# Norms by column chunks, and a leaner woven stream, in a two-block transformer kernel

**Trace summary.** How to read it: one execution, slowest core, us unless ns; L and a number is a source line. 1 busy time by engine, 2 the same in 40 slices (tenths; PEclk the granted TensorE clock), 3 DMA queues, 4 the chain that set the end, 5 groups by cost and what they waited for, 6 DMA issues and landing times.

```text
span 2937.3 us, 35056 instructions
## 1 busy us (share of the span) xinstructions
PE 2713.9 (92%) x12877; PEld 2259.9 (77%) x12877; DVE 1958.7 (67%) x2076; ACT 1231.9 (42%) x1281; POOL 65.6 (2%) x36
## 2 busy tenths in 40 slices
PE   1499999999699999999987999999989999999997
PEld 1387978788578888888875788888868888888886
DVE  6769788788666666666656556555556777666666
ACT  1145252454344444444434454444444444444443
POOL 0000000112000000000000000000000000000000
PEclk8699999999899999999998999999999999999999
DMA  8676656556466666666644545766545656666664
GB/s 342 247 245 198 221 202 227 186 173 228 159 229 220 216 204 218 215 206 215 216 147 130 157 140 165 217 198 192 190 139 184 193 177 195 190 188 190 186 189 147
DMA packets 268972, 578.53 MB, mean 197 GB/s; under 512 B 19640, under 2 KB 20560, under 8 KB 263376
## 3 DMA queue, kind: packets, MB, share of 16 engines
q1 hardware_dynamic: 268880, 577.27, 61.1%
HBM read 575.11 MB, written 2.10 MB: 197 GB/s over the span
## 4 chain that ended last, share of the span: by engine, by line
PE 84%; DVE 10%; ACT 2%; DMA 2%; issue 1%; SPq 0%; DVEq 0%; POOL 0%; ACTq 0%; POOLq 0%
PE bank L422 25%; PE bank L427 25%; PE bank L423 25%; PE bank L660 5%; DVE acc L1693 3%; PE bank L657 2%; DVE w_lo L412 2%; DVE gd_t L1895 1%; ACT junk L1143 1%; DVE op_a_lo L1594 1%; DMA early<-in_w_ada 1%; PE bank L1015 0%; DMA ada_raw<-in_w_ada 0%; DVE acc_w L1625 0%; DMA raw<-in_w_ff 0%
## 5 line engine op out<-in xcount | busy, mean ns | idle before, releaser
L412 DVE TENSOR_TENSOR w_lo<-raw,w_hi 128x1024 fp32r<-128x1024 f32 x880 | 1076.2, 1229 | 676.9 <-ACT w_hi L407 675.1
L407 ACT ACTIVATE w_hi<-raw 128x1024 fp32r<-128x1024 f32 x880 | 930.9, 1059 | 1240.1 <-PE bank L427 1107.2
L422 PE MATMUL bank<-w_hi,op_a_hi 128*128 128x512 f32 x2272 | 902.6, 397 | 10.1 <-DVE op_a_lo L1594 4.4
L423 PE MATMUL bank<-w_hi,op_a_lo 128*128 128x512 f32 x2272 | 888.8, 391 | 0.0
L427 PE MATMUL bank<-w_lo,op_a_hi 128*128 128x512 f32 x2272 | 611.0, 391 | 9.6 <-DVE w_lo L412 9.4
L422 PEld LDWEIGHTS bank<-w_hi,op_a_hi 128*128 128x128 f32 x2272 | 429.8, 189 | 101.4 <-issue 15.2
L427 PEld LDWEIGHTS bank<-w_lo,op_a_hi 128*128 128x128 f32 x2272 | 427.2, 188 | 103.0 <-DVE w_lo L412 13.9
L423 PEld LDWEIGHTS bank<-w_hi,op_a_lo 128*128 128x128 f32 x2272 | 429.5, 189 | 86.7 <-issue 1.3
L422 PE MATMUL bank<-w_hi,hid_hi 128*128 128x512 f32 x832 | 326.5, 392 | 2.5 <-issue 2.5
L423 PE MATMUL bank<-w_hi,hid_lo 128*128 128x512 f32 x832 | 323.9, 389 | 0.0
L427 PE MATMUL bank<-w_lo,hid_hi 128*128 128x512 f32 x832 | 222.7, 389 | 0.0
(11 more groups left out here) (231 smaller groups left out, 2033.6 us busy)
## 6 DMA issues: line engine op xcount, KB each, us to landing
raw<-in_w_in SPq DMA_DIRECT2D x264, 512.0 KB, 4.6
raw<-in_w_ff SPq DMA_DIRECT2D x256, 512.0 KB, 3.8
raw<-in_ffn_w_up SPq DMA_DIRECT2D x176, 512.0 KB, 4.0
ada_raw<-in_w_ada SPq DMA_DIRECT2D x96, 512.0 KB, 5.6
raw<-in_ffn_w_down SPq DMA_DIRECT2D x88, 512.0 KB, 4.6
early<-in_w_ada SPq DMA_DIRECT2D x32, 1024.0 KB, 13.4
raw<-in_w_out SPq DMA_DIRECT2D x32, 512.0 KB, 5.1
ada_raw_f<-in_w_ada SPq DMA_DIRECT2D x32, 512.0 KB, 4.6
```

The costliest lines, as they stand in the source:

```text
L407: nc.scalar.activation(w_hi[:, gj % RAW], raw[:, j % RAW], ACT.Copy).then_inc(hi_ready, 1)
L412: nc.vector.tensor_tensor(w_lo[:, gj % RAW], raw[:, j % RAW], w_hi[:, gj % RAW].bitcast(F32), ALU.subtract).then_inc(lo_ready, 1)
L422: nc.tensor.matmul(where[:, t], hi(kt + k, tok), w_hi[:, s, k], start=first and k == 0, stop=False)
L423: nc.tensor.matmul(where[:, t], lo(kt + k, tok), w_hi[:, s, k], start=False, stop=False)
```

**Starting point.**

| | us |
|---|---|
| time, median of 3 runs (2934.87 to 2941.55) | 2940.97 |
| the profiled execution | 2939.05 |
| its span in the trace | 2937.3 |
| TensorE (PE) busy | 2713.9 (92%) |
| VectorE (DVE) busy | 1958.7 (67%) |
| ScalarE (ACT) busy | 1231.9 (42%) |
| GpSimd (POOL) busy | 65.6 (2%) |

**Task.**

```python
def rmsnorm(x, w):
    y = x * lax.rsqrt(jnp.mean(x * x, axis=-1, keepdims=True) + EPS)
    return y * w

def first_block(x, c, ...):
    sh_m, sc_m, gt_m, sh_f, sc_f, gt_f = jnp.split((silu(c) @ w_ada + b_ada)[:, None, :], 6, axis=-1)
    h = rmsnorm(x, pre_mix_norm) * (1.0 + sc_m) + sh_m
    proj = h @ w_in                                    # 2048 x 8208
    o_hg = hgrn2_group(proj[..., :HG_COLS], ...)       # heads: rmsnorm(o, norm_w) * silu(g_out)
    o_gdn = gdn_group(proj[..., HG_COLS:], ...)        # 4-tap conv, delta rule, the same head norm and gate
    y = jnp.concatenate([o_hg, o_gdn], axis=-1) @ w_out
    x = x + gt_m * rmsnorm(y, post_mix_norm)
    h = rmsnorm(x, pre_ffn_norm) * (1.0 + sc_f) + sh_f
    y = jnp.square(jax.nn.relu(h @ w_ff1)) @ w_ff2     # 2048 x 8192, 8192 x 2048
    return x + gt_f * rmsnorm(y, post_ffn_norm)

def second_block(h, ...):
    z = rmsnorm(h, norm_mix_g) @ w_in                  # b_a, c_a, v_a, q, k, v, gl_a, gl_b
    y_a, y_b = ...                                     # convolution branch, attention branch
    g_a, g_b = sigmoid(gl_a + b_gate_a), sigmoid(gl_b + b_gate_b)
    h = h + (g_a * y_a + g_b * y_b) @ w_mix_out
    up = centred_dwconv3(rmsnorm(h, norm_ffn_g) @ ffn_w_up, ffn_conv_w) + ffn_conv_b
    a, gv = up[..., :D_FF_2], up[..., D_FF_2:]
    h = h + (silu(a) * gv) @ ffn_w_down                # 5632 x 2048
    return rmsnorm(h, norm_final_g)
```

**Change tried.** Norms between sections: squares are summed by chunks of 512 columns as the chunks are finished, the gate row is multiplied in by chunks, the gated residual is one fused operation, and the gate row itself is made some steps earlier. The norms ahead of `two` and `ffn2` turn the raw rows; their gain is applied as the turned tile is evicted, and the row's root (`r_two`, `r_three`) as the products are evicted. Ahead of `ffn2` the quarters are turned during the last chunks of `two`, the last one after two pieces of `ffn2`. The last rows leave in halves by two engines. Woven stream: three tiles of unit products per group of delta heads become transposes; last levels compute only the quarter that is not zero; a tap of the convolution moves to ScalarE, the head norm's gain to the eviction of the turned tile, GpSimd's products and memsets to VectorE. Weight splits run on past the end of a section. Cut to its core:

```diff
 # TensorE
-units(T("grow"), lambda u, o: mul(o, XT[:, u], upper), gd["gc"], g + 1)
+units(T("grow"), lambda u, o: turned(o, XT[:, u]), gd["gc"], g + 1)
-units(T("beta"), lambda u, o: mul(o, PP[:, u], ident), gd["kb"], g + 1)
+units(T("beta"), lambda u, o: turned(o, PP[:, u]), gd["kb"], g + 1)
-units(T("p0"), lambda u, o: mul(o, CT[:, u], ident), gd["x"], LEVELS * g + 1)
+units(T("p0"), lambda u, o: turned(o, CT[:, u]), gd["x"], LEVELS * g + 1)
+# last level of the delta heads, quarters only
+units(T(f"p{lev}"), lambda u, o: mul(o[HALF:, :HALF], CT[:HALF, u, HALF:], X_[:HALF, u, :HALF]), ...)
+units(T(f"px{lev}"), lambda u, o: mul(o[:HALF, HALF:], PP[HALF:, u, :HALF], XT[HALF:, u, HALF:]), ...)
+# last level of the HGRN2 heads
+units(T(f"lev{lev}"), lambda u, o: mul(o[:HALF, HALF:], KE0[:, u, :HALF], QE0[:, u, HALF:]), ...)
 # TensorE, between sections
-turn_rows("op2", 2)
+for q in range(2):
+    pe.wait_ge(norm_src, NT + q + 1)
+    turn_rows(2, q)
...
+                if n in (1, 3):
+                    turn_rows(2, 2 + n // 2)
+                if TWO_END.get(n - 2, 0) and SECOND[TWO_END[n - 2]][0] == "mix":
+                    turn_rows(3, c)
-            turn_rows("op3", 3)
+                    if k == 3 and j == 2:       # in first_chunk of ffn2
+                        pe.wait_ge(taken[SECOND_LAST % 2], two_uses(SECOND_LAST) + 1)
+                        turn_rows(3, 3)
-GT_STEP = STEPS - 2
+GT_STEP = STEPS - 11
 # ScalarE
+            def squares(src, c, into):
+                st.link(f(into[:, 0:CH], src[:, 0, part], ACT.Square, accum_out=parts[:, 0, c:c + 1]))
+                f(into[:, 0:CH], src[:, 1, part], ACT.Square, sq_part, accum_out=parts[:, 1, c:c + 1])
+            def scaled_hi(k, q, gain):
+                for kt in range(4):
+                    x = 4 * q + kt
+                    ins = f(op_a[0][:, x], flat(n)[:, kt * SEQ:(kt + 1) * SEQ], ACT.Copy, scale=gain[:, x:x + 1])
+                ins.then_inc(op_hi, 1)
-            rms(Y1, junk_y, (taken[0], u[0]), (taken[1], u[1]))
-            rms(X, junk, (norm_src, 1))
+            squares_out(3)
+            root(1)
+            for t in range(NT):
+                act.wait_ge(norm_src, t + 1)
+                st.link(f(junk_y[:], X[:, t], ACT.Square, accum_out=sq_sum[:, t:t + 1]))
+                def last_tap(x, name, c):
+                    for j in range(GH):
+                        ins = f(<dst of head j>, <tile of head j>, ACT.Copy, scale=col("gdn_conv")[:, k:k + 1])
-                f(proj2[:, :, CH * c:CH * (c + 1)], pair(k % 2), ACT.Copy, taken[k % 2])
+                act.wait_ge(r_ready, 1)
+                for t in range(NT):
+                    ins = f(proj2[:, t, CH * c:CH * (c + 1)], pair(k % 2)[:, t], ACT.Copy, scale=r_two[:, t:t + 1])
 # VectorE
-            def residual(r, y, gate, x, x_from):
-                newton(r)
-                for t in range(NT):
-                    st.link(v.scalar_tensor_tensor(out=y[:, t], in0=y[:, t], scalar=r_n[:, t:t + 1], in1=gate[:],
-                                                   op0=ALU.mult, op1=ALU.mult))
-                st.link(tt(x[:], x_from[:], y[:], ALU.add))
-                v.tensor_copy(r_b, r_n).then_inc(norm_src, 1)
+            gather(1)
+            times_gate(Y1, 3, acc_w)
+            newton(1)
+            for t in range(NT):
+                v.scalar_tensor_tensor(out=X[:, t], in0=Y1[:, t], scalar=r_n[:, t:t + 1], in1=X0[:, t],
+                                       op0=ALU.mult, op1=ALU.add).then_inc(norm_src, 1)
+                    tt(blocks(KE[lev % 2], lev)[:, :, :h], blocks(K, lev)[:, :, :h], blocks(DD[lev % 2], lev)[:, :, :h],
+                       ALU.mult, hg["ke"])
-            operand("op3", 3, 5, col("ffn2"), None, GEMM["ffn2"])
+            scaled_lo(3, 3, col("ffn2"))
+            gather(4)
+            newton(5, r_three, 2)
-                if n + 2 < TWO_STEPS:
+                if n >= 2:
                     split_lo(dve, g, n + 2, n + 2)
 # GpSimd
-            for g in range(GROUPS):
-                gate_norm("gdn", gd, g, 1)
-            for t in (QE0, QE1, KE0, KE1, A):
-                ins = p.memset(t[:], 0.0)
-                    p.tensor_tensor(blocks(KE[lev % 2]), blocks(K), blocks(DD[lev % 2]), ALU.mult).then_inc(hg["ke"], 1)
-                gate_norm("hg", hg, g, 0)
```

More of the change, by code:

```diff
@@ L356, in two_blocks @@
         op_lo = sem("op_lo")
+        sq_part = sem("sq_part")
+        sq_ready = sem("sq_ready")
+        r_ready = sem("r_ready")
         stored = sem("stored")
@@ L371, in two_blocks @@
         f2 = {n: sem("f2_" + n) for n in ("made", "cva", "cvg", "e", "h", "hi", "lo", "sum")}
-        fin = {n: sem("fin_" + n) for n in ("out",)}
+        fin = {n: sem("fin_" + n) for n in ("out", "rest")}
         block = ctx.enter_context(nc.Block())
@@ L629, in _ @@
                     load_w("ffn2", s + 256, g + 256, 2 * c + k, w_piece(w_dn, FF2 // P - 4 + PK * k, CH * c))
-            for t in range(NT):
-                sp.wait_ge(fin["out"], t + 1)
-                sp.dma_start(o_out[:, t], XN[:, t]).then_inc(stored, 16)
-            sp.wait_ge(stored, 16 * NT)
+            for h in range(2):
+                for t, s in ((0, fin["out"]), (1, fin["rest"])):
+                    part = slice(D // 2 * h, D // 2 * (h + 1))
+                    sp.wait_ge(s, h + 1)
+                    sp.dma_start(o_out[:, t, part], XO[:, t, part]).then_inc(stored, 16)
+            sp.wait_ge(stored, 16 * 2 * NT)
         @block.tensor
@@ L925, in _ @@
             next(stage, None)
-            turn_rows("op1", 1)
+            for q in range(4):
+                turn_normed(q)
             u_ff = USES["ffn"]
@@ L948, in up_turning, with down @@
                         turn()
-            def down(i, g, gj, between=None):
+            def down(i, g, gj, between=None, begin=None):
                 pe.wait_ge(ff["hi"], i + 1)
                 pe.wait_ge(ff["lo"], i + 1)
+                if begin:
+                    begin()
                 for c in range(4):
@@ L1175, in round_rows, with root @@
                     f(op_a[0][:, 4 * q:4 * q + 4], X_T[:, 4 * q:4 * q + 4] if k == 0 else H32[:, q % 2], ACT.Copy, op_hi)
-                    if k or q < 3:
+                    if k == 0 and q < 3:
                         split_hi(act, g, q, g, q)
+            squared = [0]
+            def squares(src, c, into):
+                part = slice(CH * c, CH * (c + 1))
+                if squared[0]:
+                    act.wait_ge(sq_part, squared[0])
+                st.link(f(into[:, 0:CH], src[:, 0, part], ACT.Square, accum_out=parts[:, 0, c:c + 1]))
+                f(into[:, 0:CH], src[:, 1, part], ACT.Square, sq_part, accum_out=parts[:, 1, c:c + 1])
+                squared[0] += 1
+            def root(n):
+                act.wait_ge(sq_ready, n)
+                st.link(f(r_a, sq_sum, ACT.Ln, scale=1.0 / D, bias=eps))
+                f(rstd, r_a, ACT.Exp, rms_raw, scale=-0.5)
+            def scaled_hi(k, q, gain):
+                n = TILE[(f"op{k}", 0, f"t{q}")]
+                take(n)
+                for kt in range(4):
+                    x = 4 * q + kt
+                    ins = f(op_a[0][:, x], flat(n)[:, kt * SEQ:(kt + 1) * SEQ], ACT.Copy, scale=gain[:, x:x + 1])
+                ins.then_inc(op_hi, 1)
             act.wait_ge(ones_set, 1)
@@ L1240, in W @@
                     act.wait_ge(gd[name], g * n + k)
+                def last_tap(x, name, c):
+                    take(T(name))
+                    for j in range(GH):
+                        k = 24 * 3 + HEADS * x + g * GH + j
+                        ins = f(tile(c).rearrange("p (j n) -> p j n", j=GH)[:, j],
+                                flat(T(name)).rearrange("p (j n) -> p j n", j=GH)[:, j], ACT.Copy,
+                                scale=col("gdn_conv")[:, k:k + 1])
+                    ins.then_inc(gd["tap"], 1)
                 def silu(x, c):
@@ L1295, in gdn_stages @@
                     take(T(f"p{lev}"))
-                    f(tile(PP), flat(T(f"p{lev}")), ACT.Copy, gd["p"])
+                    if lev < LEVELS - 1:
+                        f(tile(PP), flat(T(f"p{lev}")), ACT.Copy, gd["p"])
+                    else:
+                        f(PP[HALF:, :, :HALF], flat(T(f"p{lev}"))[HALF:].rearrange("p (u n) -> p u n", n=P)[:, :, :HALF],
+                          ACT.Copy, gd["p"])
                     yield
@@ L1385, in keep_out, with squares_out @@
                 f(Y1[:, :, CH * c:CH * (c + 1)], pair(c % 2), ACT.Copy, taken[c % 2])
+            def squares_out(c):
+                act.wait_ge(hg["lo"], GROUPS)
+                act.wait_ge(taken[c % 2], USES["out"][c % 2] + 3 + c // 2)
+                squares(Y1, c, junk_y)
             stage = stages()
             for n in range(STEPS):
-                if n + 3 < STEPS:
-                    split_hi(act, 0, n + 3, 0, n + 3)
+                split_hi(act, 0, n + 3, 0, n + 3)
```

(152 more changed lines are left out.)

193 lines of the change are left out of this document (115 added, 78 removed), and 4 rows, old and new, of the table gd.

**Predicted.** The prediction took TensorE to bound the kernel, full outside a few stops. Its terms, for the stops, end, leaner tiles and freed tap, summed to 59 us, giving 2882 us; with new stalls 2885 us, between 2866 and 2912 us.

**Effect.** Change in run time: -1.7%.

The changed kernel took 2887.99 us (median of 4 runs, 2885.74 to 2891.85) against 2937.92 us for the kernel before: a ratio of 0.9831, 95% interval 0.9812 to 0.985, or 49.9 us less. The profiled executions have spans of 2937.3 and 2886.8 us.

What follows compares the result with a forecast made beforehand.

Steps and rivals of the forecast that it cites:

- GpSimd's products: Woven stream: VectorE takes over 14, 512 columns falling from 898 to nearer 650 ns, so its load stays about even.
- the three stops and the end: TensorE's stops: after out projection 14 us, after first feed-forward 16, ahead of last feed-forward 13; end by halves 4.
- The gate row: Its adds after the out projection move into the stream; 5.0 us of the first stop's about 14 us.
- the first norm: After the out projection: gate row moved, squares cut, add fused, second squares overlapped; about 14 us gained.
- TensorE's leaner tiles: Woven stream: at 1.78 us a tile, six become transposes at half the instructions, six shrink in last levels; about 9 us.
- The freed tap: Woven stream: the convolution tap taken off VectorE gives perhaps 3 us.
- The strongest way to slower: VectorE, with GpSimd's products and memsets, outlasts TensorE in each level, and scattered quarters hold up weight splits: 2955 us.
- The head: One of TensorE's four waits for XN, the normed rows, is at the head; forecast as not touched.
- the 3 us kept for new stalls: Whole kernel: allowance for some new stalls, taking the forecast from 2882 us to 2885 us.

**Why the prediction came out right, and where its steps did not.**

The forecast was 2885 us, from 2866 to 2912 us; measured were 2887.99 us.

**The main cause** of the 49.9 us is that the norms between the sections were taken off TensorE's path. A kernel with the new norms alone, and the old woven stream, took 2900.73 us, 36.2 us less than before; in its trace, as in that of the full change, TensorE's three waits for the rows fell from 59.3 us (25.3 + 24.5 + 9.5) to 21.9 us (14.4 + 7.5), with waits of 5.0 and 4.2 or 4.3 us for split weights behind them. The second cause is one tap of a convolution that moved from VectorE to ScalarE: with only the tap moved back the kernel took 2902.12 us, 14.1 us more.

**The stops.** The forecast took 14 + 16 + 13 + 4 = 47 us for the three stops and the end. The split of one and the same piece of weights, timed in both traces, tells what has been gained up to there: 16.8 + 14.1 + 9.8 + 3.4 = 44.1 us. The ways named for it are in the chain after: squares of one quarter (0.73 us each), no separate add, the second squares half hidden. Ahead of the last feed-forward it said that VectorE would have to finish the last quarter before it split more weights; the trace has that wait, 4.2 us, and the transposes of the earlier quarters cost about 2.7 us inside the stream.

**The gate row was the step priced wrongly.** The forecast moved it into the stream as if that cost nothing. The stretch of the stream ahead of the first stop grew by 7.3 us. TensorE had 4.4 us more to do there, of which 3.7 us are the row's column sums, which stood in the stop before and so are part of the 16.8 us gained there. It idled 2.9 us more: three of the row's loads, of 6.0, 11.7 and 6.9 us, stand in the chain that ended last. So the first norm gave 16.8 - 7.3 = 9.5 us where 14 us were forecast, and the norms as a whole 36.8 us by the traces, not 47. With the additions and the row put later the loss in the stream went and came back in the stop, because VectorE was then busy for 13.6 of 14 us (2889.87 us).

**TensorE's leaner tiles: 9 us forecast, about 2 us measured.** The sizes were right (1.78 us fell to 0.89 us for a transposed tile and 1.07 us for a quarter tile), but the step that TensorE alone bounds those stages failed. With all these tiles put back the kernel took 2889.88 us, 1.9 us more, within the noise. In the delta heads TensorE then had 8.0 us more to do and took 2.9 us longer, as its waits for VectorE were 4.0 instead of 9.1 us: more than half of the time saved had turned into waits. Ahead of the first stop its idle time was 0.5 instead of 3.4 us: there the leaner stream had run into the gate row's loads. With the tap back on VectorE instead, the rest of the leaner stream gained nothing: 2902.12 us against 2900.73 us with the whole old stream.

**The freed tap: 3 us forecast, 14.1 us measured.** The mechanism was right, VectorE's taps hold TensorE up, but the clock was left out. With the tap back TensorE waited 3.5 us for a group's squares, and the same four passes then took 3.45 us at the lower clock; with the tap on ScalarE the wait was 1.8 us, the clock stayed at full speed and they took 1.96 us. Such falls of the clock came in five places of the delta heads against two. In these heads TensorE had 7.1 us more idle time with the tap back and, for nearly the same matmuls, 6.5 us more busy time.

**GpSimd's products.** The forecast was that they would leave VectorE's load even, since a product of 512 columns would shrink from 898 to about 650 ns. It is 689 ns, VectorE's busy time in those heads went from 137.25 to 138.22 us, and their length from 155.78 to 155.66 us. The 898 ns were not the price of a product beside GpSimd, but a mean: 0.68 us where no GpSimd instruction overlapped it, 1.32 us on average where one did. The strongest way to slower, VectorE outlasting TensorE in each level, did not come true. No run moves GpSimd's products alone: with TensorE's old tiles put back these heads took 158.42 us, so the smaller tiles may hide a cost of the move, but kernels with the same work there vary from 154.78 to 157.48 us.

**The head** was left out of the sum as untouched; by the traces it lost 2.7 us, with a wait for the rows of 31.5 instead of 28.3 us. That wait was 31.3 to 31.6 us in every kernel with the changed stream, the one with the tap moved back too, and 27.9 us with the norms alone; why is not shown.

So the total was right in part by luck, because errors met: 3 us too much for the stops and the end, 7 us of the gate row and 3 us of the head that were not seen, and 7 us of the tiles that were not there, against 11 us too little for the tap and the 3 us kept for new stalls. The chance of 0.93 for faster stood beside a forecast of 2885 us, 1.9% below the 2940.97 us known then; measured was a gain of 1.7%, clear of the noise, so that word holds only if faster begins below 2%.

**What to carry to other kernels.**

Where TensorE is full except between sections, look at the chain of a norm there: squares summed by the chunk as it is finished, and a row's root applied behind the next matmul, take whole passes over the rows off the path. In a stream woven from several engines, find out which engine each stage waits for before making another lighter: time saved on an engine that then waits is not saved, and a small cut on the one that holds the others can count for more than its own time. Work moved earlier takes its loads with it, so check that they land at the new pace.

**What the runs showed of the hardware.**

- A wait of 1.8 us left TensorE's granted clock at 1.00, one of 3.5 us brought it to 0.79 over the 8 us around it, and matmuls started 0.43 instead of 0.23 us apart behind other such waits. The Trainium skill, "TensorE: Matmul & The Clock Gate", Part 1 ("What's actually happening"), names the two levels, 1.2 and 2.4 GHz, and ties the lower one to an idle array; these rows agree. But one and the same wait of 2.5 us, at the end of the `ffn` loop, left the clock at 1.00 in four traces (the kernel before, the full change, and the full change with the later gate row or with TensorE's old tiles), and at 0.72 to 0.75 over 6 us in three others (only the norms changed, only the stream changed, and the full change with the tap moved back), which moved single terms by about 1.6 us.
- In the kernel before, VectorE's products of 512 columns took 0.68 us where no GpSimd instruction overlapped them and 1.32 us on average, up to 2.85 us, where one did; without GpSimd's products all of them took about 0.69 us. The Trainium skill, "SBUF — State Buffer", section "SBUF: two separate sides", says that an instruction of VectorE with two inputs in SBUF and one of GpSimd that reads SBUF take turns on a shared pair of ports; the trace agrees: of the 17 products that one overlapped 12 took more than 1 us, and none of the other 31 did.
